# The order of a head's output products in a gated recurrence on TensorE

**Profile.** One profiled execution on the slowest core, in us unless ns is written; L12 is line 12 of the kernel. 1 busy time (PEld: TensorE's weight loads), 2 busy tenths in 40 slices (PEclk: granted clock), 3 DMA queues, 4 the chain that ended last, 5 costly groups with the idle time before them and its releaser, 6 DMA issues. The chain is left out here.

```text
span 1834.9 us, 22325 instructions
## 1 busy us (share of the span) xinstructions
PE 1720.7 (94%) x8178; PEld 960.4 (52%) x8178; DVE 787.1 (43%) x2007; ACT 437.8 (24%) x1063; POOL 114.0 (6%) x141
## 2 busy tenths in 40 slices
PE   6999999999998999999999998989899999998776
PEld 3656555476677888756333332322368455533222
DVE  6566664525666645364222222222555554321114
ACT  4323223205552000013111110101222441322221
POOL 1100000000100000000000000000100000011100
PEclk9999999999999999999999999999999999999999
DMA  9846453721120622388999999999512225899995
GB/s 359 322 180 254 162 226 119 264 75 50 44 78 23 229 93 89 128 337 341 421 426 427 426 427 426 427 427 426 219 47 76 92 115 229 307 411 426 426 425 233
DMA packets 65977, 468.51 MB, mean 255 GB/s; under 512 B 10838, under 2 KB 12182, under 8 KB 44496
## 3 DMA queue, kind: packets, MB, share of 16 engines
q1 hardware_dynamic: 51456, 396.67, 53.6%
q0 software_dynamic: 13264, 66.30, 9.2%
q10 hardware_dynamic: 1152, 4.19, 0.6%
HBM read 456.48 MB, written 28.61 MB: 264 GB/s over the span
## 5 line engine op out<-in xcount | busy, mean ns | idle before, releaser
L2492 PE MATMUL moe_ps<-moe_up,moe_hg 128*64 128x512 f32 x1520 | 354.1, 603 | 47.5 <-DMA moe_up<-in_exp_in 21.8
L2492 PEld LDWEIGHTS moe_ps<-moe_up,moe_hg 128*64 128x64 f32 x1520 | 103.8, 137 | 284.0 <-issue 243.2
L2530 PE MATMUL moe_ps<-moe_down,moe_midT 128*64 128x512 f32 x720 | 161.1, 596 | 9.9 <-DMA moe_down<-in_exp_down 6.1
L571 PE MATMUL mx_pair<-hT,hg_w 128*128 128x512 f32 x336 | 149.1, 597 | 0.3 <-DMA hg_w<-in_w_hg 0.3
L2615 ACT ACTIVATE moe_sig<-moe_ps 128x512 f32<-128x512 f32 (+1 forms) x32 | 15.7, 490 | 515.6 <-PE moe_ps L2492 515.5
L2654 DVE SCALAR_TENSOR_TENSOR moe_res<-moe_ps,moe_route_slot_share,moe_gain 128x512 f32<-128x512 f32 x64 | 45.1, 746 | 162.7 <-PE moe_ps L2530 162.7
L2530 PEld LDWEIGHTS moe_ps<-moe_down,moe_midT 128*64 128x64 f32 x720 | 50.3, 137 | 100.1 <-issue 93.1
L571 PEld LDWEIGHTS mx_pair<-hT,hg_w 128*128 128x128 f32 x336 | 62.2, 190 | 72.8 <-issue 71.9
L220 DVE CUSTOM_DVE_ANT_0 rest_w<-rest_w,onT 128x1024 f32<-128x1024 f32 x80 | 92.6, 1219 | 8.4 <-DMA rest_w<-in_mod_late 8.4
L2669 DVE TENSOR_TENSOR x<-x,moe_ps 128x512 f32<-128x512 f32 x56 | 38.5, 687 | 121.7 <-PE moe_ps L2464 121.7
L2644 DVE COPY moe_midT<-moe_ps 128x512 f32<-128x512 f32 (+1 forms) x32 | 17.8, 557 | 115.6 <-PE moe_ps L2509 115.5
(11 more groups left out here) (508 smaller groups left out, 2672.4 us busy)
## 6 DMA issues: line engine op xcount, KB each, us to landing
moe_down<-in_exp_down SPq DMA_DIRECT2D x44, 2048.0 KB, 39.3
moe_up<-in_exp_up SPq DMA_DIRECT2D x31, 2048.0 KB, 35.9
moe_up<-in_exp_gate SPq DMA_DIRECT2D x31, 2048.0 KB, 34.1
moe_up<-in_exp_in SPq DMA_DIRECT2D x31, 2048.0 KB, 33.2
rest_w<-in_mod_second POOLq DMA_DIRECT2D x7, 2560.0 KB, 15.5
hg_w<-in_w_hg SPq DMA_DIRECT2D x32, 512.0 KB, 7.0
rest_w<-in_mod_rest POOLq DMA_DIRECT2D x8, 2048.0 KB, 9.1
xn<-in_w_merge SPq DMA_DIRECT2D x32, 512.0 KB, 4.4
```

The source lines that it names most:

```text
L571: last = pe.matmul(proj[bank][:, :], w[s][:, kc, :], k.hT[:, kc, :], start=(kc == 0), stop=(kc == KC - 1))
L2492: last = pe.matmul(self.up_ps[u][e * SLOTS:(e + 1) * SLOTS, :], self.hg[m % 2][:, kc, e * SLOTS:(e + 1) * SLOTS], part, start=(kc == 0), s ...
L2530: last = pe.matmul(self.res_ps[side][e * SLOTS:(e + 1) * SLOTS, :], self.midT[:, f, e * SLOTS:(e + 1) * SLOTS], w[:, e, side * 512:(side + ...
```

**Old kernel.**

| | before |
|---|---|
| time, median of three runs | 1834.47 us (1832.76 to 1835.33) |
| span of the profiled execution | 1834.9 us |
| TensorE matmul busy in it | 1720.7 us (94%) |
| VectorE busy | 787.1 us (43%) |
| ScalarE busy | 437.8 us (24%) |
| mean transfer rate | 255 GB/s |

**Computes.**

```python
q_in = qc * jnp.exp(b)
k_in = kc * jnp.exp(-b)
k_end = kc * jnp.exp(b_last - b)
att = jnp.einsum('nbhid,nbhjd->nbhij', q_in, k_in)
att = jnp.where(causal, att, 0)
o_intra = jnp.einsum('nbhij,nbhje->nbhie', att, vc)
upd = jnp.einsum('nbhcd,nbhce->nbhde', k_end, vc)
decay = jnp.exp(b_last[:, :, :, 0, :])
...
    o_n = jnp.einsum('bhcd,bhde->bhce', q_n, S)
    S = dec_n[..., None] * S + u_n
...
o = o_intra + o_inter
```

**Modification.** The four intra-chunk products are issued in a loop of their own, ahead of the wait for `chain_done`, and the products with the states follow in a second loop. The flag `start` is set on the first intra-chunk product alone, where each had it before.

```diff
 def outputs(n):
     pe.wait_ge(S["att_ready"], n + 1)
+    for c in range(TC):
+        pe.matmul(tr_out[:, c * P:(c + 1) * P], att[:, c, :], v_tok[:, c, :],
+                  start=(c == 0), stop=False, skip_group_check=True)
     pe.wait_ge(S["chain_done"], n + 1)
     for c in range(TC):
-        last = pe.matmul(tr_out[:, c * P:(c + 1) * P], att[:, c, :], v_tok[:, c, :],
-                         start=True, stop=False, skip_group_check=True)
         for r in range(QC):
             ch = c * QC + r
             if ch:
```

**Estimate beforehand.** The prediction took TensorE to bound the recurrence. Outputs of 2.2 in place of 2.99 us save 0.8 us a head, 6.4 us over eight heads, taken as 6 us: 1828.5 us, range 1825.5 to 1831.5.

**Effect.** The kernel now needs 0.6% less time.

The changed kernel takes 1823.64 us (median of four runs, 1822.63 to 1825.22) against 1834.9 us for the kernel before in the same runs (1832.76 to 1835.4). The ratio is 0.994, with a 95% interval of 0.9925 to 0.9955: some 11 us less. The profiled execution has a span of 1822.8 us, against 1834.9 us before.

The account below looks back on a forecast made before the run.

Parts of the forecast that it names:

- TensorE bounds the recurrence, and running ahead of the wait for the states gains nothing: Recurrence: TensorE's largest group idles 0.3 us against 149.1 us busy, so moving work ahead of the wait gains nothing by itself.
- A change between the full-width and the 32-column shape costs 0.15 to 0.2 us, and seven in a head become one: A head's output products on TensorE: each change of shape costs some 0.15 to 0.2 us; seven become one.
- After grouping, the thirty state passes take about 1.2 us, 2.2 us in all, 6.4 us for eight heads: A head's outputs: 0.98 us intra-chunk plus about 1.2 us state products, 2.2 in place of 2.99; 6.4 us over eight heads.
- The later stages shift as a whole, less a little for transfers that do not: After the heads: later stages start earlier by the heads' gain, a little kept back, so 6 us of the 6.4 us.
- The rival: thirty narrow passes in a row do not overlap, 3.7 us a head: State products in a head's outputs: 0.123 us each, 4.7 us a head, kernel about 1848 us; chance of slower 0.03.

**Why the prediction gave the direction and too little of the gain.**

The measured outcome is 11.3 us less (1834.9 to 1823.64 us). The main cause is the grouping: a head's outputs on TensorE take 1.99 us in place of 2.99, 8.0 us for eight heads. With the idle stretches at the end of the recurrence filled in both orders, so that neither profile loses clock there, the two orders are 8.2 us apart (1832.3 and 1824.06 us, good to some 3 us by their scatter), and their profiles 7.98 us from the first head's outputs to the next stage. In the two profiles compared, the rest lies in the stage that follows, 4.4 us shorter: mostly 3.4 us of two projections at TensorE's lower clock and 1.2 us of a shorter wait for a weight. Other stretches moved by less than a microsecond.

*TensorE bounds the recurrence, and running ahead of the wait for the states gains nothing.* Right. With the grouped order and the wait put back ahead of all products, a head's outputs stayed at 2.00 us and the kernel took 1825.7 us. With the flag `start` alone changed, it took 1835.1 us against 1835.45, no difference that the runs show.

*A change between the full-width and the 32-column shape costs 0.15 to 0.2 us, and seven in a head become one.* Right. With seven, three and one changes the first head's outputs took 2.99, 2.32 and 1.99 us, 0.167 us for each on the average. In the heads inside the loop the middle order, two groups of two token tiles each, took 2.47 us, which stays open. The Trainium skill (TensorEngine Tiling (Array Packing), Key Properties) says that changing the tiling mode, as opposed to the tile, drains TensorE. The trace agrees in so far as a change costs time, 0.167 us here, and the weight load behind one stands idle for 0.20 us; no row shows the drain itself.

*After grouping, the thirty state passes take about 1.2 us, 2.2 us in all, 6.4 us for eight heads.* This term was mis-sized. The thirty passes took 1.01 us from their start to the next group's. I had taken as their measure the 1.17 us that a row gives as the duration of the 32 passes that update the states, which have another shape, and rounded it up; by starts those took 1.11 us (102.12 to 103.23), as the duration includes a tail that overlaps what follows. The head saved 1.00 us and not 0.8, and eight heads 8.0 us. With this alone the forecast would have been 1826.5 us (1834.47 - 8.0), inside the range of 1825.5 to 1831.5.

*The later stages shift as a whole, less a little for transfers that do not.* This step failed. The later stage changed its length: in the profiles it was 4.4 us shorter (52.54 and 48.10 us), and in the times there are about 3 us beyond the heads' 8.0 that I had no term for. In the kernel before, TensorE stands idle for 1.93 us and 2.05 us at the end of the recurrence, and in the profile it then has a granted clock of 0.80 over the next stage's first projection, which takes 8.80 us where the changed kernel's takes 7.10 us at 1.00. The changed kernel has the same two idle stretches (1.92 and 2.04 us) and lost clock behind the first alone. The delay lets another transfer go ahead of a key weight, for which TensorE then waits 2.66 us, where the changed kernel has a wait of 1.46 us, and another projection runs at 0.80. The clue was in the trace ahead of the forecast: two equal projections of 8.8 and 7.0 us, one of them behind an idle stretch. That the idle stretches cost time was shown on the kernel before: with spare products in its idle time, and its order of outputs untouched, no projection was slow and it ran at 0.9981 of its time (0.9972 to 0.9989), some 4 us less. The Trainium skill (Advanced Engine Details and Errata, Clock Domains) says that the array's clock is gated to 1.2 GHz when it is idle. The kernel before agrees, its 0.80 being the mean of a part at 1.2 and a part at 2.4 GHz; behind the changed kernel's idle stretch of 2.04 us the granted clock was 1.00.

What stays open is how surely the changed order avoids the slow projections. The grouped kernel with its wait put back has the same order of work on TensorE, had both slow projections in its profile, and took about 2 us more than the changed kernel. An idle stretch of 1.9 to 2.0 us was followed by the lower clock in some profiles and not in others. So 8 us belong to the change by its own mechanism, and the last 3 us came with it in the runs measured; that they must come was not shown. Nor are they far clear of the noise: 8.0 us alone would be a ratio of 0.9956, and the measured one is 0.994 (0.9925 to 0.9955).

*The rival: thirty narrow passes in a row do not overlap, 3.7 us a head.* It did not happen; they took 1.01 us.

**What to carry to other kernels.**

Where TensorE mixes products of two array shapes, count the changes of shape: here each cost 0.167 us on the average, more than a full 128-column pass (0.123 us), and issuing all products of one shape before the other took a third off the stretch at no cost elsewhere. To price a regrouped sequence, use the distance between starts and not a row's duration, which contains an overlapping tail (1.01 against 1.07 us). And when a change moves the time by a few microseconds, compare equal instructions behind each idle stretch of TensorE in both traces first: two slow projections were 3.4 us of difference that the diff doesn't show.

**What the runs showed of the hardware.**

- Column-tiled products with different moving data overlap well in a long run: thirty passes of 128 columns in 1.01 us, where eight full passes take 0.98 us.
- Equal idle stretches of TensorE were followed by the lower clock in some profiles and not in others. One of 1.93 us was followed by a granted clock of 0.61 (over 289.6 to 293.6 us in the kernel before); one of 1.92 us in the changed kernel had its slow part begin over a microsecond later, in the updates (2.09 in place of 1.17 us); the changed kernel's second, of 2.04 us, had none.
- With two such stretches filled with spare products of about their length, no slow part followed, at next to no time of the filling's own: the key transposes behind the first started 2.01 us after the filling did (286.92 to 288.93), the projection behind the second some 0.15 us later than without it (5.26 in place of 5.11 us after the last head's outputs began), and the kernel was some 4 us faster.
